# Filler products on TensorE while the experts are chosen

**Profiler page.** One profiled execution on the slowest core, in us unless ns is written; L12 is line 12 of the kernel. 1 busy time (PEld: TensorE's weight loads), 2 busy tenths in 40 slices (PEclk: granted clock), 3 DMA queues, 4 the chain that ended last, 5 costly groups with the idle time before them and its releaser, 6 DMA issues. The chain is left out here.

```text
span 3083.9 us, 41336 instructions
## 1 busy us (share of the span) xinstructions
PE 2784.7 (90%) x14110; PEld 1909.9 (62%) x14111; DVE 1691.8 (55%) x3401; ACT 1102.9 (36%) x2274; POOL 1038.6 (34%) x1019
## 2 busy tenths in 40 slices
PE   8989999999967799999999899999899999569990
PEld 4668888888865456665555566666444455457670
DVE  6675556655548666666666588887222222422237
ACT  0012222222236355555545466666211122123332
POOL 1267777867723302112130201100122333033333
PEclk9999999999988799999999999999999999689995
DMA  3333234232355001111020211100754243365848
GB/s 130 133 131 110 103 109 159 108 110 103 103 164 178 33 8 61 37 66 31 10 76 20 71 33 42 42 1 1 239 157 113 94 157 134 128 230 211 349 157 340
DMA packets 147479, 345.35 MB, mean 112 GB/s; under 512 B 13536, under 2 KB 61280, under 8 KB 141152
## 3 DMA queue, kind: packets, MB, share of 16 engines
q1 hardware_dynamic: 132080, 286.87, 27.0%
q0 software_dynamic: 12672, 46.14, 4.1%
q10 hardware_dynamic: 2544, 9.96, 0.9%
HBM read 230.01 MB, written 112.92 MB: 111 GB/s over the span
## 5 line engine op out<-in xcount | busy, mean ns | idle before, releaser
L566 ACT ACTIVATE p_kept<-p_a 128x256 f32<-128x256 f32 x336 | 128.6, 383 | 462.3 <-PE p_a L512 462.3
L1538 DVE CUSTOM_DVE_ANT_0 b_prob_s<-b_pq,b_sel 128x640 f32<-128x640 f32 (+5 forms) x192 | 168.5, 910 | 130.2 <-PE b_pq L1430 123.5
L1391 POOL TENSOR_TENSOR b_rate<-gates,b_total 128x256 f32<-128x256 f32 x64 | 37.9, 612 | 578.9 <-DVE b_total L1552 578.9
L1466 PE MATMUL b_po<-b_probT,vsw 128*64 128x256 f32 (+1 forms) x1824 | 231.8, 372 | 0.0
L1833 DVE CUSTOM_DVE_ANT_0 d_prob<-d_pq,d_bias 128x1024 f32<-128x1024 f32 (+6 forms) x192 | 168.0, 909 | 69.3 <-PE d_pq L1725 66.8
L1490 ACT ACTIVATE b_prob_s<-b_prob_s,b_neg 128x1152 f32<-128x1152 f32 (+15 forms) x128 | 152.7, 1194 | 130.0 <-DVE b_neg L1546 129.9
L1430 PE MATMUL b_pq<-ks,b_q 64*128 64x512 f32 (+3 forms) x688 | 165.1, 544 | 20.5 <-PEq L60 11.6
L1561 DVE COPY b_probT<-b_pt 128x512 f32<-128x512 f32 (+1 forms) x253 | 152.3, 629 | 46.4 <-PE b_pt L1453 46.3
L1725 PE MATMUL d_pq<-d_keys,d_q 64*128 64x512 f32 (+3 forms) x576 | 166.9, 563 | 4.6 <-DVE d_seg_max L1833 3.6
L1453 PE MATMUL b_pt<-ident,b_prob_s 128*128 128x128 f32 x1088 | 158.5, 282 | 7.5 <-DVE b_probT L1561 7.1
L1466 PEld LDWEIGHTS b_po<-b_probT,vsw 128*64 128x64 f32 x1824 | 107.3, 136 | 92.0 <-issue 54.3
(11 more groups left out here) (388 smaller groups left out, 6072.5 us busy)
## 6 DMA issues: line engine op xcount, KB each, us to landing
projT<-p_result SPq DMA_DIRECT2D x64, 512.0 KB, 2.8
p_w<-in_wt SPq DMA_DIRECT2D x16, 1024.0 KB, 7.2
p_w_more<-in_wt SPq DMA_DIRECT2D x16, 1024.0 KB, 6.4
gates_T<-projT SPq DMA_DIRECT2D x64, 256.0 KB, 4.0
wgu<-in_w_gu SPq DMA_DIRECT2D x4, 4096.0 KB, 14.4
wgu<-y SPq DMA_DIRECT2D x32, 512.0 KB, 8.4
p_xin<-in_x SPq DMA_DIRECT2D x16, 512.0 KB, 3.9
mergedT<-m_stage SPq DMA_DIRECT2D x32, 256.0 KB, 3.7
```

The source lines that it names most:

```text
L1466: mm = nc.tensor.matmul(po[u % 2][g * HD:(g + 1) * HD, o:o + w], s.vsw[:, kb, v0 + g * HD:v0 + (g + 1) * HD], probT[:, f % 4, g * w:(g + 1 ...
L1538: nc.vector.tensor_tensor_reduce(out=to, in0=pq[g][:, 0:nb * P], in1=away, scale=slopes[PAIRS * g + i], scalar=-3e38, op0=ALU.add, op1=ALU ...
```

**Starting point.**

| | us |
|---|---|
| median of three runs | 3089.17 |
| profiled execution | 3085.72 |
| its span in the trace | 3083.9 |
| TensorE busy in the span | 2784.7 (90%) |
| VectorE busy in the span | 1691.8 (55%) |
| mean granted clock of TensorE | 0.951 |

**Task.**

```python
g_idx = jnp.argmax(g_logits, axis=-1)                      # 1 of 4 groups
g_w = jnp.take_along_axis(g_prob, g_idx[:, None], axis=1)
e_logits = jnp.take_along_axis(e_logits, g_idx[:, None, None], axis=1)[:, 0]
top_v, top_i = lax.top_k(e_logits, MOE_TOPK)               # 2 of 4 experts of that group
top_w = jax.nn.softmax(top_v, axis=-1) * g_w
...
h = jax.nn.silu(jnp.einsum('nd,edf->nef', xf, w_gate)) * jnp.einsum('nd,edf->nef', xf, w_up)
y = jnp.einsum('nef,efd->nd', h * combine[:, :, None], w_down)
```

**Patch.** TensorE gets filler products in the choice of experts: the identity matrix times the routing logits (128 x 320, float32), written to a new PSUM tensor `idle` that nothing reads. 16 of them run at the start of the phase ahead of the first wait, 38 after the two counting products, 2 ahead of the wait for each of the chunks 2 to 4, and 26 after the last table product: 86 in all. They stand in TensorE's program order, so that what follows them starts after them.

```diff
+        idle = ctx.enter_context(nc.psum_tensor("r_idle", [P, 512], fp32))
...
         @block.tensor
         def _(pe):
+            def keep_busy(count):
+
+                flat = s.logits[:].rearrange("p t c -> p (t c)")
+                for _ in range(count):
+                    nc.tensor.matmul(idle[:, 0:NT * (NG + NX)], s.ident[:], flat, start=True, stop=True)
+
+            keep_busy(16)
             pe.wait_ge(const_in, 96)
             pe.wait_ge(group_ready, 1)
             nc.tensor.matmul(pc[:].rearrange("p t x -> p (t x)"), before[:], both[:].rearrange("p t g e -> p (t g e)"), start=True, stop=True)
             nc.tensor.matmul(pn[:].rearrange("p t x -> p (t x)"), ones[:], both[:].rearrange("p t g e -> p (t g e)"), start=True, stop=True).then_inc(counted, 1)
+            keep_busy(38)
             for t in range(NT):
                 if t % 4 == 0:
+                    if t:
+                        keep_busy(2)
                     pe.wait_ge(hot_ready, t // 4 + 1)
                 for k in range(2):
                     mm = nc.tensor.matmul(pm[:].rearrange("p a b -> p (a b)"), lo_hot[:, t, k, :], put[:, t, k].rearrange("p a b -> p (a b)"),
                                           start=(t == 0 and k == 0), stop=(t == NT - 1 and k == 1))
             mm.then_inc(table_ready, 1)
+            keep_busy(26)
```

**Outcome.** The kernel needs nearly the same time, 0.44% more.

The kernel with the fillers takes 3104.87 us (median of six runs, 3098.35 to 3110.96); before it took 3089.55 us in six runs (3085.5 to 3094.16). The ratio is 1.0044, with a 95% interval from 1.0032 to 1.0057, so the fillers cost about 14 us. The span of the profiled execution grew from 3083.9 to 3096.0 us.

A forecast was written before the change was run, and what follows sets the result against it. VectorE's chain was taken to bound the kernel where the change acts. Fillers overrunning TensorE's waits end near 2721 us; with 8 us to restart, experts start 17 us later, giving 3106 us, range 3098 to 3112.

The forecast's parts named there:

- 26 fillers: After the last table product: about 14 us, ending near 2721 us, so TensorE reaches the barrier last.
- The price of a filler: Each filler of 320 columns: 0.54 us at full clock, estimated from products of 512 columns at about 0.86 us.
- 38 fillers: After the counting products: 20.4 us against a wait of 14.2 us, ending near 2697 us, when chunk 1 is long ready.
- strongest way to the other side: A filler takes about 0.27 us; all 86 take 23 us, hide in 38 us of waits; kernel 3086 us; chance of faster 0.05.
- TensorE's busy chain: TensorE's queue from the first filler at about 2664.7 us to the last near 2721 us, without waits from chunk 1 on.
- 16 fillers, from half clock: At the phase's start: 11 us, with 5 us at half clock; counting products start near 2676 us instead of 2672.3.
- four chunks and 6 fillers: Table products: four chunks at about 1.7 us each and 6 fillers end near 2707 us, against 2698 before.
- the restart: Behind the barrier: experts start 8 us after the last engine, counted from VectorE's end at 2704.4 us before the change.
- nothing comes back behind the barrier: Between barrier and first turn of rows TensorE idles 8 us again, so no gain from the clock was expected there.

**Why the prediction was right, and where a term was off.**

**The main cause.** The fillers are longer than the waits into which they were put, and they stand in TensorE's queue ahead of work that others need. The 38 after the counting products took 20.46 us, where TensorE had waited 14.20 us; the last 26 took 14.18 us, where GpSimd, the last engine at the barrier before, had come 9.1 us after TensorE's last product. The choice of experts grew from 47.69 to 61.92 us, by 14.23 us, and the kernel by about 14 us (ratio 1.0044, 1.0032 to 1.0057). With the last 26 fillers alone the phase grew by 4.79 us, and with all but these by 9.13 us. With 52 fillers counted to fit the waits it shrank by 1.42 us, and with all 86 at half length it grew by only 1.75 us. So in this phase it is their length against the waits, and not their presence, that costs. For the whole kernel this is shown less sharply: with the fitted fillers its time was that of before (ratio 1.0, 0.9988 to 1.0012), but with all 86 at half length it took 2.5 to 9 us more, of which the phase holds 1.75 us and the rest is unexplained.

**The price of a filler was right.** The prediction took 0.54 us for a filler of 320 columns from products of 512 columns that took about 0.86 us each. The 38 fillers after the counting products took 2694.84 - 2674.38 = 20.46 us, or 0.538 us each. The Trainium skill says, in "FP8 and Floating Point Precision", section TensorE Precision Notes, that a true float32 product takes four passes through the array; by that, if each pass takes one cycle a column, 320 columns at 2.4 GHz would take 0.533 us, an estimate with which the trace agrees. The prediction's strongest way to the other side was a filler at half the price, 0.27 us, because the identity stays loaded, so that all 86 hide in the waits. As a price it was wrong, and so was its reason: the trace has 172 weight loads for the 172 product records of the fillers, so the identity was loaded anew for each of them. That fillers of that price nearly hide was right: with fillers of 160 columns the loss in the phase shrank to 1.75 us.

**TensorE's busy chain was right in nearly every term.** The prediction added up the work in TensorE's queue as if it never ran empty from the first filler to the last, and in the kernel with the fillers it never did. In us:

| stretch of TensorE's queue | forecast | measured |
|---|---|---|
| 16 fillers, from half clock | 11 | 10.86 |
| 38 fillers | 20.4 | 20.46 |
| four chunks and 6 fillers | 10 | 10.35 |
| 26 fillers | 14 | 14.18 |
| from TensorE's end to the first turn of rows | 8 | 5.17 |

At 0.538 us 16 fillers would take 8.6 us at full clock; they took 2.3 us more, since the clock was at half when they began: the granted clock was still 0.50 from 2666 to 2667 us and was 0.98 in the next microsecond, 4.3 us after the first filler's start at 2662.66. The Trainium skill's page "TensorE: Matmul & The Clock Gate", section What's actually happening, says that half rate is the default and that activity lifts it. For the fillers the trace agrees: the granted clock was 1.00 from 2680 to 2700 us, where they keep TensorE busy without a gap. But it was 0.50 from 2650 to 2660 us, while products of 20 and 128 columns, with gaps of 1.17 us between groups, were running for 8.46 of these 10 us.

**The mis-sized term was the restart.** The restart is the time from the last engine's arrival at the barrier to the first turn of rows (TensorE's first product of the experts phase). The prediction measured 8 us from VectorE's end (2704.4 us) to the first turn of rows before, took VectorE for the last engine at the barrier, and added these 8 us to TensorE's end: 17 us in all. VectorE wasn't the last. GpSimd's DRAIN, the instruction in which an engine waits at the end of the phase until, by the rows, its own work is done, ended at 2707.2 us, in the microsecond after the traffic of its two gathers had died out. From the last arrival to the first turn it takes 5.2 us, in both kernels (2712.39 - 2707.2, and 2724.54 - 2719.37). TensorE therefore had 2.8 us more room at the barrier than was counted: 17 less 2.8 is 14.2 us. With the last 26 fillers alone the phase took 52.48 us; the count from GpSimd's drain said 52.5 and that from VectorE's end 55.4. That the drain waits for the gathers is read from when both end; it wasn't tried by itself. That the median, 3104.87 us, still came within 1.2 us of the 3106 us forecast is luck: the forecast counted 2.8 us too much, and the six runs spread over 12.6 us.

**That nothing comes back behind the barrier was right, and little ahead of it.** The prediction expected about 1 us back from the faster clock in the counting products, up to 2.5 us in the table, and nothing behind the barrier. The counting products fell from about 1 us each to 0.43 (from start to start), and the four chunks of the table from 9.54 us to four times 1.76 us. But these gains lie on TensorE's side, and even without fillers VectorE had waited only 0.23 us for the counts and 3.22 us for the table. The clock was at half again 2.3 us after the last filler, and the first turn took 1.97 us before and after. The 52 fillers counted to fit the waits show how much was there to win: 1.42 us of the phase, 0.05% of the kernel.

**What to carry to other kernels.**

A filler costs nothing only while its queue is empty again before the work behind it is called for, so count the fillers by a measured price per product, the first ones at the half clock, against each wait by itself. Before spending the slack ahead of a barrier, look up which engine arrives last there, drains behind transfers included, since that sets the slack. And ask first what the faster products would shorten: here VectorE's chain set the pace, and even fillers counted to fit took 1.42 us off this phase in a kernel of 3089 us.

**What the runs showed of the hardware that was not expected.**

GpSimd's drain at the end of the phase took 5.0 to 5.6 us in the six profiles, while the row gathers that it had issued were on their way, and in four of the six (before, with all fillers but the last 26, with the 52 counted to fit, and with all 86 at half length) it was what the barrier waited for. TensorE's own drain record started 5.01 us before the end of the last filler in all three kernels that end the phase with fillers of 320 columns (0.269 us a record), and 2.61 us before it with fillers of 160 columns (0.134 us a record): in both cases some 19 product records were still to be run when the queue's sequencer had passed them. What sets that number wasn't tried.
